# Transposing the tokens and the hidden rows of the expert blocks on DVE in 32x32 blocks, with two gather buffers

### Which function is being tuned?

```python
def expert_block(args):
    xblk, e = args
    hid = jax.nn.silu(xblk @ w1[e]) * (xblk @ w3[e])   # w1, w3: 1024 x 512
    return hid @ w2[e]                                 # w2: 512 x 1024
...
out = jnp.zeros((T + 1, D), h.dtype).at[slot_tok].add(yb * slot_w[:, None])[:T]
```

### What does the change do?

The host permutes the rows of w1, w3 and w2, so that each partition's row of a weight set is one contiguous run of 16 KB in memory (4096 float32), and so that a transpose within each 32x32 block gives the operand that a matmul needs. DVE transposes `xg` to `xT` in one instruction, and each half of `hid` to `hidT` in one. There are two buffers `xg`. TensorE does all gate matmuls (w1, k = 0 to 7, four groups of 128 hidden columns), then all up matmuls (w3), then the down matmuls, and no transposes; gate waits for w1 alone. SiLU is one instruction of 128x128 (after gate), the multiply is two of 128x64 (after up).

```diff
-        xg, xT, sl, hid = (part(QW) for _ in range(4))
-        yo = [part(QW) for _ in range(2)]
-        hidT = part(4 * BLK)
+        xT, sl, hid, hidT = part(QW), part(P), part(P), part(P)
+        xg, yo = [part(QW) for _ in range(2)], [part(QW) for _ in range(2)]
...
             def load_gate_up(b, e):
                 for W, src, arrived_in in ((W1[b], w1, w1_in[b]), (W3[b], w3, w3_in[b])):
-                    sp.dma_start(W.rearrange("p (q r) -> p q r", q=Q4),
-                                 src[0][e].rearrange("o (q p c) f -> (o p) q (c f)", q=Q4, p=P)).then_inc(arrived_in, 16)
+                    sp.dma_start(W, src[e].rearrange("o p w -> (o p) w")).then_inc(arrived_in, 16)
             def load_down(b, e):
-                sp.dma_start(W2[b].rearrange("p (k f) -> p k f", k=4),
-                             w2[0][e].rearrange("o (k p) f -> (o p) k f", p=P)).then_inc(w2_in[b], 16)
+                sp.dma_start(W2[b], w2[e].rearrange("o p w -> (o p) w")).then_inc(w2_in[b], 16)
...
# GpSimd
-            with pool.Fori(0, total) as j:
-                pool.wait_ge(xg_t, j + 1)
-                nc.gpsimd.tensor_copy(pick[:], slot_tok[:, bass.ds(j + 1, 1)]).then_inc(pick_ready, 1)
-                pool.wait_ge(pick_ready, picks)
-                pool.reg_add(picks, picks, 1)
-                gather()
+            for s in range(2):
+                gather(s)
+            with pool.Fori(0, pairs) as j:
+                for s in range(2):
+                    pool.wait_ge(xT_ready, j * 2 + s + 1)
+                    nc.gpsimd.tensor_copy(pick[:, s:s + 1], slot_tok[:, bass.ds(j * 2 + s + 2, 1)]).then_inc(pick_ready, 1)
+                    pool.wait_ge(pick_ready, picks)
+                    pool.reg_add(picks, picks, 1)
+                    gather(s)
...
# ScalarE
-                    for half in range(2):
-                        act.wait_ge(gu_done[half], j * 2 + s + 1)
-                        nc.scalar.activation(sl[2 * BLK:P, half * P:(half + 1) * P], bank(2 + half)[0:2 * BLK, 0:P], ACT.Silu).then_inc(silu_out, 1)
-                    evac_block(j * 2 + s + 2)
+                    act.wait_ge(gate_done, j * 2 + s + 1)
+                    nc.scalar.activation(sl, bank(2)[:, 0:P], ACT.Silu).then_inc(silu_out, 1)
...
# DVE
+            dve.wait_ge(xg_in[0], 16)
+            V.transpose(xT, xg[0]).then_inc(xT_ready, 1)
             with dve.Fori(0, pairs) as j:
                 for s in range(2):
+                    dve.wait_ge(silu_out, j * 2 + s + 1)
+                    dve.wait_ge(up_done, j * 2 + s + 1)
                     for half in range(2):
-                        f = slice(half * P, (half + 1) * P)
-                        dve.wait_ge(silu_out, j * 4 + 2 * s + half + 1)
-                        V.tensor_tensor(hid[2 * BLK:P, f], sl[2 * BLK:P, f], bank(2 + half)[2 * BLK:P, 0:P], ALU.mult).then_inc(hid_ready[half], 1)
-                        dve.wait_ge(ht_done, j * 4 + 2 * s + half + 1)
-                        V.tensor_copy(hidT[:, half * 2 * BLK:(half + 1) * 2 * BLK], bank(4 + half)[:, 0:2 * BLK]).then_inc(ht_evac[half], 1)
+                        f = slice(half * 2 * BLK, (half + 1) * 2 * BLK)
+                        V.tensor_tensor(hid[:, f], sl[:, f], bank(3)[:, f], ALU.mult).then_inc(hid_ready, 1)
+                        dve.wait_ge(hid_ready, j * 4 + s * 2 + half + 1)
+                        V.transpose(hidT[:, f], hid[:, f]).then_inc(hidT_ready, 1)
+                    dve.wait_ge(xg_in[1 - s], j * 16 + 16 + 16 * s)
+                    V.transpose(xT, xg[1 - s]).then_inc(xT_ready, 1)
                     dve.wait_ge(y_done, j * 2 + s + 1)
...
# TensorE
-                    pe.wait_ge(w1_in[b], i * 16 + 16)
-                    pe.wait_ge(w3_in[b], i * 16 + 16)
-                    pe.wait_ge(xT_evac, blocks)
-
-                    for half in range(2):
+                    pe.wait_ge(xT_ready, blocks)
+                    for W, arrived_in, o, done in ((w1v, w1_in, bank(2), gate_done), (w3v, w3_in, bank(3), up_done)):
+                        pe.wait_ge(arrived_in[b], i * 16 + 16)
                         for k in range(KD):
-                            if half and k == KD // 2:
-                                transpose_hidden(0)
-                            q, c = k // 2, k % 2
-                            x_k = xT[:, c * P + q * BLK:c * P + (q + 1) * BLK]
                             for g in range(4):
-                                f = slice((2 * half + g % 2) * P, (2 * half + g % 2 + 1) * P)
-                                last = M(bank(2 + half)[g * BLK:(g + 1) * BLK, 0:P], lhsT=x_k, rhs=(w1v, w3v)[g // 2][:, k, f],
-                                         start=(k == 0), stop=(k == KD - 1))
-                        last.then_inc(gu_done[half], 1)
+                                last = M(o[g * BLK:(g + 1) * BLK, 0:P], lhsT=xT[:, k * BLK:(k + 1) * BLK],
+                                         rhs=W[:, k, g * P:(g + 1) * P], start=(k == 0), stop=(k == KD - 1))
+                        last.then_inc(done, 1)
...
                     for k in range(4):
-                        if k == 2:
-                            transpose_hidden(1)
-                            pe.wait_ge(xg_in, arrivals)
-                            pe.reg_add(arrivals, arrivals, 16)
-                            transpose_tokens()
                         if k % 2 == 0:
-                            pe.wait_ge(ht_evac[k // 2], blocks)
+                            pe.wait_ge(hidT_ready, halves_done)
+                            pe.reg_add(halves_done, halves_done, 1)
...
# host
+    for k, groups, cols in (("w1", Q4, DE), ("w3", Q4, DE), ("w2", DE // P, D)):
+        w = np.asarray(inputs[k])[0].reshape(NE, groups, -1, BLK, cols)
+        given[k] = np.ascontiguousarray(w.transpose(0, 1, 3, 2, 4).reshape(NE, P, -1))
```

More of the change, by code:

```diff
@@ L213, in block_kernel @@
         slot_tok = sb("slot_tok", [P, MAX_BLOCKS + 2], i32)
-        pick = sb("pick", [P, 1], i32)
+        pick = sb("pick", [P, 2], i32)
         ps = ctx.enter_context(nc.psum_tensor("ps", [P, 8 * 512], f32))
@@ L259, in block_kernel @@
         pick_ready = sem("pick_ready")
[L260 to L264, removed]
+        xg_in, xT_ready = [sem("xg_in0"), sem("xg_in1")], sem("xT_ready")
+        gate_done, up_done, silu_out, hid_ready, hidT_ready, y_done, y_scaled = (sem(n) for n in (
+            "gate_done", "up_done", "silu_out", "hid_ready", "hidT_ready", "y_done", "y_scaled"))
         y_out = [sem("y_out0"), sem("y_out1")]
@@ L367, in _ @@
                     sp.wait_ge(signal, value)
-                sp.dma_start(dst.rearrange("p (q r) -> p q r", q=Q4),
-                             src[0][2:3].rearrange("o (q p c) f -> (o p) q (c f)", q=Q4, p=P)).then_inc(arrived_in, 16)
+                sp.dma_start(dst, src[2]).then_inc(arrived_in, 16)
             sp.wait_ge(rt_done, NT)
@@ L378, in load_expert @@
                 sp.wait_ge(w3_in[b - 1], turn * 16 + (16 if b else 0))
-                sp.wait_ge(gu_done[1], last)
+                sp.wait_ge(up_done, last)
                 load_gate_up(b, bass.ds(e, 1))
@@ L429, in _, with gather @@
                 pool.wait_ge(n2_out[b], 16 * NT // 2)
-            def gather():
+            def gather(s):
                 nc.gpsimd.indirect_dma_start(
-                    out=xg, out_offset=None, in_=n2_d,
-                    in_offset=bass.IndirectOffsetOnAxis(ap=pick[:, 0:1], axis=0)).then_inc(xg_in, 16)
+                    out=xg[s], out_offset=None, in_=n2_d,
+                    in_offset=bass.IndirectOffsetOnAxis(ap=pick[:, s:s + 1], axis=0)).then_inc(xg_in[s], 16)
             pool.wait_ge(plan_ready, 1)
-            total = pool.value_load(bendi[0:1, NE - 1:NE], min_val=1, max_val=MAX_BLOCKS)
+            pairs = pool.value_load(paired[0:1, 3:4], min_val=1, max_val=MAX_BLOCKS // 2)
             picks = pool.alloc_register("picks")
@@ L440, in _ @@
             pool.wait_ge(table_ready, 1)
-            nc.gpsimd.tensor_copy(pick[:], slot_tok[:, 0:1]).then_inc(pick_ready, 1)
+            nc.gpsimd.tensor_copy(pick[:], slot_tok[:, 0:2]).then_inc(pick_ready, 1)
             pool.wait_ge(pick_ready, 1)
-            gather()
-            with pool.Fori(0, total) as j:
-                pool.wait_ge(xg_t, j + 1)
-                nc.gpsimd.tensor_copy(pick[:], slot_tok[:, bass.ds(j + 1, 1)]).then_inc(pick_ready, 1)
-                pool.wait_ge(pick_ready, picks)
-                pool.reg_add(picks, picks, 1)
-                gather()
+            for s in range(2):
[7 more added lines that the diff above has]
+                    gather(s)
             pool.wait_ge(blocks_out, 1)
@@ L672, in _ @@
                               gates_d[1:2, q * QW:(q + 1) * QW].broadcast_to([BLK, QW])).then_inc(fin_rows, 16)
-            def evac_block(count):
-                act.wait_ge(xg_t, count)
-                nc.scalar.activation(xT, bank(0)[:, 0:QW], ACT.Copy).then_inc(xT_evac, 1)
```

(12 more changed lines are left out.)

### Where does the old version spend its time?

One profiled execution on the slowest core, in us unless ns is written; L12 is line 12 of the kernel. 1 busy time (PEld: TensorE's weight loads), 2 busy tenths in 40 slices (PEclk: granted clock), 3 DMA queues, 4 the chain that ended last, 5 costly groups with the idle time before them and its releaser, 6 DMA issues.

```text
span 1466.4 us, 36613 instructions
## 1 busy us (share of the span) xinstructions
PE 1256.2 (86%) x15588; PEld 810.1 (55%) x15589; DVE 626.6 (43%) x1476; ACT 285.0 (19%) x624; POOL 133.7 (9%) x206
## 2 busy tenths in 40 slices
PE   5899999989999997899938889888786888888763
PEld 3445455535555555455526667666565666666531
DVE  4565576606666666278871111111111111121137
ACT  1200122224444442012111111111010111111112
POOL 0000100000000000000001111111110111111144
PEclk9998999989999996799959999999997998999977
DMA  9955600020000022321294686899999999969963
GB/s 322 335 173 203 230 0 0 16 100 1 1 1 0 1 58 115 105 77 67 94 385 177 240 337 253 325 362 366 361 350 341 371 348 366 364 238 361 361 238 137
DMA packets 98969, 299.96 MB, mean 205 GB/s; under 512 B 8762, under 2 KB 20186, under 8 KB 98796
## 3 DMA queue, kind: packets, MB, share of 16 engines
q1 hardware_dynamic: 72784, 250.62, 45.7%
q10 hardware_dynamic: 18428, 23.69, 4.7%
q0 software_dynamic: 7712, 25.05, 4.6%
HBM read 275.20 MB, written 24.13 MB: 204 GB/s over the span
## 4 chain that ended last, share of the span: by engine, by line
PE 49%; DMA 35%; DVE 9%; issue 3%; ACT 2%; SPq 1%; ACTq 1%; POOL 0%; POOLq 0%; DVEq 0%
DMA ring<-in_w 19%; PE ps L1294 13%; PE ps L1501 8%; DMA area<-in_w 8%; DMA area<-n_d,pick 6%; PE ps L1567 4%; PE ps L1426 4%; PE ps L1370 3%; PE ps L1582 2%; PE ps L1321 2%; PE ps L1260 1%; PE ps L1347 1%; PE ps L1537 1%; PE ps L1429 1%; PE ps L1404 1%
## 5 line engine op out<-in xcount | busy, mean ns | idle before, releaser
L1294 PE MATMUL ps<-hx,ring 128*128 128x512 f32 x544 | 260.5, 618 | 5.0 <-DVE hx L829 4.2
L1567 PE MATMUL ps<-ring,area 128*32 128x128 f32 x6400 | 211.5, 288 | 31.9 <-DMA ring<-in_w 24.2
L1567 PEld LDWEIGHTS ps<-ring,area 128*32 128x32 f32 x6400 | 188.7, 116 | 49.9 <-issue 41.7
L1164 DVE TENSOR_TENSOR area<-area,ps 64x128 f32<-64x128 f32 x156 | 45.5, 292 | 279.2 <-ACT area L691 279.2
L1294 PEld LDWEIGHTS ps<-hx,ring 128*128 128x128 f32 x544 | 100.6, 197 | 107.9 <-issue 107.0
L1567 PE MATMUL ps<-area 128*32 128x128 f32 x3584 | 115.2, 283 | 6.5 <-issue 3.9
L691 ACT ACTIVATE area<-ps 64x128 f32<-64x128 f32 x156 | 42.0, 269 | 396.9 <-PE ps L1567 396.9
L1501 PE MATMUL ps<-ring 128*128 128x512 f32 x256 | 115.3, 606 | 2.9 <-DVE ring L942 2.9
L1567 PEld LDWEIGHTS ps<-area 128*32 128x32 f32 x3584 | 102.3, 114 | 16.7 <-issue 11.9
L1582 PE MATMUL ps<-ring,area 128*32 128x256 f32 x1600 | 106.5, 384 | 1.7 <-DMA ring<-in_w 1.6
L1169 DVE TENSOR_TENSOR area<-ps,area 128x256 f32<-128x256 f32 x78 | 33.1, 425 | 163.1 <-PE ps L1582 163.1
(11 more groups left out here) (265 smaller groups left out, 1392.6 us busy)
## 6 DMA issues: line engine op xcount, KB each, us to landing
ring<-in_w SPq DMA_DIRECT2D x66, 2048.0 KB, 14.6
area<-in_w SPq DMA_DIRECT2D x30, 2048.0 KB, 13.3
ring<-in_ada_w SPq DMA_DIRECT2D x12, 2048.0 KB, 10.1
ring<-in_w_in SPq DMA_DIRECT2D x5, 2048.0 KB, 10.3
y_d<-area ACTq DMA_DIRECT2D x78, 128.0 KB
y_d<-area POOLq DMA_DIRECT2D x8, 512.0 KB, 12.9
area<-in_x ACTq DMA_DIRECT2D x8, 512.0 KB, 4.1
n_d<-area ACTq DMA_DIRECT2D x8, 512.0 KB, 2.9
```

The costliest lines, as they stand in the source:

```text
L1164: V.tensor_tensor(hid[2 * BLK:P, f], sl[2 * BLK:P, f], bank(2 + half)[2 * BLK:P, 0:P], ALU.mult).then_inc(hid_ready[half], 1)
L1294: last = M(bank(z % 2), lhsT=stationary[:, k], rhs=hT[:, k, half * HALF:(half + 1) * HALF], start=(k == 0), stop=(k == KD - 1))
L1567: last = M(bank(2 + half)[g * BLK:(g + 1) * BLK, 0:P], lhsT=x_k, rhs=(w1v, w3v)[g // 2][:, k, f], start=(k == 0), stop=(k == KD - 1))
```

### How long did it take before?

| what | value |
|---|---|
| median of 3 runs | 1463.39 us |
| the profiled execution, its own time | 1468.26 us |
| its span in the profile | 1466.4 us |
| PE matmul busy | 1256.2 us (86%) |
| PE weight load busy | 810.1 us (55%) |
| DVE busy | 626.6 us (43%) |
| ACT busy | 285.0 us (19%) |
| POOL busy | 133.7 us (9%) |
| HBM read, written | 275.20 MB, 24.13 MB |
| 1238 to 1300 us: DMA engines' busy share, rate | 0.77, 285 GB/s |
| 1300 to 1393 us: the same | 0.95, 361 GB/s |
| chain that ended last | PE 49%, DMA 35%, DVE 9% |

### What happened to the run time?

The edit cost 5.9% of the run time.

The changed kernel takes 1551.39 us (median of 4 runs, 1550.03 to 1552.8) against 1464.76 us of the kernel before on the same chip: ratio 1.0592, 95% interval 1.0569 to 1.0615. It is 87 us slower.

What follows compares the result with a forecast made beforehand. Expert blocks were taken as bound in turns by the weight stream and one block's cycle. Gains of 16 us from gather waits and 1 to 2 us at the end, streaming stretches unchanged, gave 1446 us, range 1432 to 1460.

Steps and rivals of the forecast that it cites:

- the streaming stretches: Expert-block stretches bound by the weight stream, 302 us at 0.96 DMA busy; claimed unchanged with 16 KB rows.
- The other side: Weight loads: the new layout slows their stream by 5%, 20 us on 395 us, ending near 1468 us; slower 0.09.
- The loop on DVE: Expert blocks: transposes leave TensorE and a wait for DVE comes, about cancelling; a block takes some 6.2 us.
- a wait of 0.75 us for DVE: After a block's last up matmul, TensorE idles about 0.75 us while DVE multiplies and transposes a half.
- the two token transposes: Token transposes removed from TensorE in each expert block, counted as 2 x 0.326 us a block.
- the gather's waits in the slack stretches: Where DMA is 0.75 and 0.77 busy, about 13 blocks wait for the token gather; each gives back 1.2 us: 16 us.
- at the end: End of the expert blocks: gate starting before the up weights have come gives 1 to 2 us.
- the first slack stretch: Expert-block stretch of 93 us with DMA engines 0.75 busy, where blocks waiting for the gather would gain.

### Why was the prediction wrong?

The kernel was forecast at 1446 us, 1432 to 1460, with a chance of 0.09 for slower, and took 1551.39 us, where the kernel before took 1464.76 us.

**The step that failed** is the sentence that left the streaming stretches as they were, because rows of 16 KB per partition, in place of four of 4 KB, move the same bytes at the same DMA share. The store of the results had no term in the sum. The weight rows share the 16 DMA engines with the stores of the blocks' results, and for each of a store's packets of 1 KB some four weight packets go by. With rows of 4 KB a weight packet takes 159 ns and a store of eight packets per DMA engine 6.3 us; with 16 KB it takes 611 ns and a store about 20 us (20.8 by medians, 19.35 for one read directly), while the kernel before makes a result every 8.1 us. So DVE waited 270.2 us in the expert blocks for result buffers, and TensorE behind it; DVE had no such wait in those blocks before. This is the main cause of the measured time, and it is shown from both sides: the changed kernel with its weights in rows of 4 KB took 1449.93 us against 1551.39, and the kernel before with its weights in rows of 16 KB took 1560.35 us against 1466.42. With the rows of 16 KB kept and each store cut to one packet per engine in place of eight (so that 7/8 of the results were not stored), it took 1361.35 us.

**The other side**, the prediction's strongest way to a slower kernel, was a weight stream slowed by 5%, 20 us, to end near 1468 us (1446 + 20 makes 1466). The rows were the right suspect and the mechanism was the wrong one. While it runs the stream became faster, 425 GB/s against 361, and the loss of 87 us came through a 128 KB store that no line of the page before had as a wait.

**The loop on DVE** was forecast to take some 6.2 us a block in place of 6.34: TensorE's transposes go, a wait of 0.75 us for DVE comes. It takes 6.30 us with an idle time of 0.87 us for TensorE. One term was read too high: the two token transposes overlap, so they take 33.6 us in 69 blocks, 0.49 us a block, and not 2 x 0.326 us; the forecast of 6.2 us hardly used it. In the changed kernel with weight rows of 4 KB this loop and the second gather buffer gave 1466.42 - 1449.93 = 16.5 us; forecast were 16 us from the gather's waits in the slack stretches and 1 to 2 us at the end. The last result of that kernel was scaled at 1384.33 us of the span, in the kernel before at 1402.83, and from 936 to 1238 us its DMA engines were 0.95 busy at 359 GB/s, as before (0.96 and 361). So the claim that the streaming stretches stay holds where the rows stay as they were, and the sum of the gains holds as well. Its parts hold less well, and that they add up is partly luck. Set block against block in the two profiled executions, the results of the kernel with rows of 4 KB are scaled 1.7 us later than before at the 1st block and earlier by 9.5 us at the 9th (844.7 us before), 19.3 at the 22nd (940.9), 16.1 at the 57th (1236.0), 18.3 at the 64th (1290.3) and 18.5 at the last. So 11 us were won before 843 us, where the prediction counted nothing (the blocks begin well ahead of the 815 us named above: the first result is scaled at 781.7 us), 10 us in the first slack stretch as forecast, about 2 us in the second in place of 6, nothing to speak of at the end, and some 3 us were given back while weights streamed. How the gain divides between the second buffer, the transposes and gate's earlier start was not tried.

**TensorE's clock** is not a cause. Its mean granted clock is 0.76 of full speed in the stretch of 36 us from 943 us, a mix of its levels of 1.2 and 2.4 GHz, where TensorE mostly stood idle, and 3.64 us instead of 1.93 pass for the 32 down matmuls behind such a wait. But over 69 blocks the matmuls were busy for 418.2 us in the changed kernel and for 424.4 us with rows of 4 KB, which was 101.5 us faster.

### What carries over to other kernels?

Before the rows of a bulk load are made longer, look for the small transfers that share the DMA engines with it: count their packets per engine, multiply by the time of about four of the bulk stream's packets (the share found here), and hold that against the interval at which they are issued, not only against the number of buffers. And a transfer that shows no wait may have little slack: the packets of the store took 6.3 us of every 8.1 before the change.

### What did the runs show of the hardware?

With weight rows of 16 KB and the store cut to one packet per engine, the DMA traffic of one core, mostly weights, reached 425 GB/s over 200 us; with rows of 4 KB and whole stores it kept to 359 to 361 GB/s at a DMA share of 0.95 and 0.96. The store's own packets took 4.4% of the DMA engines' time there, which is a part of the difference; the rest was not tried. Turns between two busy queues were shared at 3.9 to 4.8 packets of the weight queue for one of the store's queue, at weight packets of 4, 8 and 16 KB alike; why four was not tried, and one packet per engine alone came through faster than that.

The Trainium skill, in "DMA: Bandwidth & Descriptors", section "Where 436 GB/s comes from", says that transfers from HBM are bound near 358 GB/s for a core, which it works out as half of what two cores share. The 359 to 361 GB/s with rows of 4 KB would fit that bound; the 425 GB/s does not, in a kernel that uses one core alone, so the bound does not hold here and the measurement decides.

DVE's transpose of 32x32 blocks in float32 took 245 ns for 128x64 and 403 ns for 128x256.
